# Moving weight splits ahead of square sums at layer 1's and the mixer's output blocks, and behind the last head's minima

### What does this kernel compute?

```python
def layer_odd(x, norm_g, w_in, b_f, w_out):
    ...
    y = jnp.concatenate([o_c.reshape(bsz, S, C_W), o_d.reshape(bsz, S, D_W)], axis=-1)
    return x + (y * jax.nn.silu(gate)) @ w_out
...
def second_block(...):
        u = rmsnorm_2(h, ff1_pre_g[i])
        h = h + 0.5 * rmsnorm_2(swiglu(u, ff1_w_gate[i], ff1_w_up[i], ff1_w_down[i]), ff1_post_g[i])
        u = rmsnorm_2(h, mix_pre_g[i])
        z = u @ w_in[i]
        ...
        o_attn = nsa_attention(q, k_cmp, heads(zvc, G), k_sel, heads(zvs, G), k_win, heads(zvw, G), gates, ...)
        o_rec = rglru_block(zx, zy, ...)
        o = jnp.concatenate([rmsnorm_2(o_attn, attn_out_g[i]), rmsnorm_2(o_rec, rec_out_g[i])], axis=-1)
        h = h + rmsnorm_2(o @ w_out[i], mix_post_g[i])
```

### What does the change do?

Three places change, and no arithmetic does. On ScalarE and VectorE, at the last unit of the mixer's first two output blocks, the split that the next step would have made is made before the drain (its square sums on ScalarE, its gain product on VectorE), and the next step then makes none. On ScalarE, in layer 1's third output block, one more unit is split before the square sums of the first residual block. On VectorE, in the mixer's heads, the split at head 46 is taken out: the two last splits now stand after the copy of the last head's probabilities and after its `write_out`, so the last head's minima are formed ahead of both.

```diff
@@ ScalarE, advance @@
 
                 for _ in range(n):
                     u = at[0]
-                    if not held:
+                    if not held and u != end_unit[MIX_OUT + 1]:
                         split_next(u + PARTS)
                     b, place = block_of[u]
                     if place == len(blocks[b][4]) - 1:
+                        if b == MIX_OUT + 1:
+                            split_next(u + 1 + PARTS)
                         drain(b)
                     at[0] += 1
 
@@ ScalarE, layer 1's third output block @@
                 act.wait_ge(res_gained, j + 1)
                 squares(res_block(j), next_ssq, j)
 
+            advance(1)
             for j in range(2):
                 advance(1)
                 last_gain(j)
-            advance(2)
+            advance(1)
 
@@ VectorE, mixer_heads @@
             def mixer_heads():
-                split_at = (33, 35, 36, 39, 40, 42, 46)
+                split_at = (33, 35, 36, 39, 40, 42)
                 u = first_unit[MIX_Q2] + PARTS
                 for n in range(32, 48):
                     ...
                 copy_probs(47)
                 split_next(u)
                 dve.wait_ge(made["attn_squared"], 2)
                 V.tensor_scalar(attn_base, attn_ssq[:, :, 0], EPS, None, ALU.add).then_inc(made["attn_based"], 1)
                 write_out(47)
-                at[0] = u + 1 - PARTS
+                split_next(u + 1)
+                at[0] = u + 2 - PARTS
```

### What does the profiler show before the change?

How to read it: one execution, slowest core, us unless ns; L and a number is a source line. 1 busy time by engine, 2 the same in 40 slices (tenths; PEclk the granted TensorE clock), 3 DMA queues, 4 the chain that set the end, 5 groups by cost and what they waited for, 6 DMA issues and landing times.

```text
span 2885.9 us, 33340 instructions
## 1 busy us (share of the span) xinstructions
PE 2863.2 (99%) x13556; PEld 2392.6 (83%) x13556; DVE 1724.6 (60%) x1640; ACT 1297.4 (45%) x1347; POOL 14.4 (0%) x20
## 2 busy tenths in 40 slices
PE   8999999999999999999999999999999999999998
PEld 7878888888898888888888888888888888888887
DVE  5469856455565655555555677676755555555575
ACT  5344545454544533333333455545533334333354
POOL 0000000000000000000000000000000000000000
PEclk9999999999999999999999999999999999999999
DMA  6545355555445555555555557543655555555554
GB/s 237 197 156 194 117 180 188 190 176 174 153 154 192 202 189 190 190 192 192 191 192 190 189 171 244 174 150 118 225 189 189 190 190 187 190 191 192 193 180 153
DMA packets 275839, 530.60 MB, mean 184 GB/s; under 512 B 8736, under 2 KB 32432, under 8 KB 275104
## 3 DMA queue, kind: packets, MB, share of 16 engines
q1 hardware_dynamic: 274992, 527.21, 54.5%
q0 software_dynamic: 752, 2.04, 0.2%
HBM read 527.12 MB, written 2.10 MB: 183 GB/s over the span
## 4 chain that ended last, share of the span: by engine, by line
PE 94%; ACT 2%; DVE 2%; issue 1%; DMA 1%; SPq 0%; DVEq 0%; ACTq 0%
PE ps L682 28%; PE ps L683 28%; PE ps L685 27%; PE ps L691 1%; ACT w_hi L1368 1%; PE ps L877 1%; DVE w_lo L2000 1%; PE ps L710 1%; PE ps L778 1%; PE ps L711 1%; PE ps L715 1%; PE ps L864 1%; PE ps L897 1%; PE ps L908 0%; PE ps L909 0%
## 5 line engine op out<-in xcount | busy, mean ns | idle before, releaser
L2000 DVE TENSOR_TENSOR w_lo<-raw,w_hi 128x2048 fp32r<-128x2048 f32 (+3 forms) x506 | 1126.9, 2231 | 720.9 <-ACT w_hi L1368 719.1
L1368 ACT ACTIVATE w_hi<-raw 128x2048 fp32r<-128x2048 f32 (+3 forms) x506 | 943.4, 1868 | 982.1 <-DMA raw<-in_ff_w_down 321.0
L682 PE MATMUL ps<-w_hi,x_hi 128*128 128x512 f32 (+4 forms) x3168 | 1230.3, 388 | 4.3 <-ACT x_hi L1544 2.6
L683 PE MATMUL ps<-w_lo,x_hi 128*128 128x512 f32 (+4 forms) x3168 | 1218.2, 385 | 0.0
L685 PE MATMUL ps<-w_hi,x_lo 128*128 128x512 f32 (+3 forms) x2944 | 1131.3, 384 | 0.0
L682 PEld LDWEIGHTS ps<-w_hi,x_hi 128*128 128x128 f32 x3168 | 595.2, 188 | 123.3 <-issue 4.7
L683 PEld LDWEIGHTS ps<-w_lo,x_hi 128*128 128x128 f32 x3168 | 595.6, 188 | 113.0
L685 PEld LDWEIGHTS ps<-w_hi,x_lo 128*128 128x128 f32 x2944 | 552.7, 188 | 108.3
L682 PE MATMUL ps<-w_hi,h_hi 128*128 128x512 f32 x640 | 249.2, 389 | 0.0
L683 PE MATMUL ps<-w_lo,h_hi 128*128 128x512 f32 x640 | 249.1, 389 | 0.0
L685 PE MATMUL ps<-w_hi,h_lo 128*128 128x512 f32 x640 | 249.0, 389 | 0.0
(11 more groups left out here) (331 smaller groups left out, 1582.8 us busy)
## 6 DMA issues: line engine op xcount, KB each, us to landing
raw<-in_w_in SPq DMA_DIRECT2D x139, 1024.0 KB, 4.9
raw<-in_ff_w_gate SPq DMA_DIRECT2D x88, 1024.0 KB, 5.0
raw<-in_ff_w_up SPq DMA_DIRECT2D x88, 1024.0 KB, 5.0
raw<-in_ff_w_down SPq DMA_DIRECT2D x88, 1024.0 KB, 5.1
raw<-in_w_out SPq DMA_DIRECT2D x45, 1024.0 KB, 5.1
raw<-in_w_ple_gate SPq DMA_DIRECT2D x16, 1024.0 KB, 5.1
raw<-in_w_in SPq DMA_DIRECT2D x8, 696.0 KB, 4.4
raw<-in_w_in SPq DMA_DIRECT2D x8, 520.0 KB, 3.8
```

The costliest lines, as they stand in the source:

```text
L682: nc.tensor.matmul(o, x[0][:, k0 + c, s], hi[:, c, 0:width], start=first and c == 0, stop=False)
L683: nc.tensor.matmul(o, x[0][:, k0 + c, s], lo[:, c, 0:width], start=False, stop=False)
L1368: nc.scalar.activation(landed_part(w_hi, u, j), landed_part(raw, u, j), ACT.Copy).then_inc(hi_ready, 1)
L2000: V.tensor_tensor(landed_part(w_lo, u, j), landed_part(raw, u, j), landed_part(w_hi, u, j).bitcast(F32), ALU.subtract).then_inc(parts_read ...
```

### What were the times without the change?

| | |
|---|---|
| median of three runs | 2887.14 us (2886.27 to 2887.92) |
| the profiled execution's own time | 2887.72 us |
| its span | 2885.9 us |
| PE (matmul) busy | 2863.2 us, 99% |
| DVE busy | 1724.6 us, 60% |
| ACT busy | 1297.4 us, 45% |
| DMA queue 1, share of 16 engines | 54.5% |
| granted TensorE clock, mean | 0.999 |

### What was predicted before the run?

The prediction took TensorE, its matmuls busy 99% of the span, to bound the kernel. It summed +2.7 + 0.7 - 0.5 to about +2.9 us, forecasting 2889.9 us, with a range of 2887.2 to 2892.0 us.

### Did it help?

The edit hardly moved the run time (+0.15%).

| | before | after |
|---|---|---|
| median of 22 runs | 2887.05 us (2886.26 to 2889.21) | 2891.0 us (2888.81 to 2893.87) |
| ratio | | 1.0015, 95% interval 1.0009 to 1.0021 |
| profiled execution, its span | 2885.9 us | 2890.8 us |
| PE busy | 2863.2 us | 2865.4 us |
| granted clock, 1972 to 1981 us | 1.00 throughout | 1.00, then 0.59 and 0.56, then 1.00 |

The change costs 3.95 us by the medians, 0.14%: inside 0.2% of the time before, and slower beyond the measurement's uncertainty.

A forecast was written before the change was run, and what follows sets the result against it.

The forecast's parts named there:

- the reorderings ahead of square sums: At layer 1's and the mixer's output blocks: both moves together gain 0.5 us, part of 1.3 us of waits.
- the earlier minima: At the mixer's last head: minima some 1.4 us earlier, ending TensorE's 0.72 us wait, a gain of 0.7 to 0.9 us.
- transposes, copy and split come to lie in series: At the mixer's last head, ahead of the half unit: it starts 2.7 us later, the minima's gain already counted.
- the last split, behind the last write-out: At the mixer's last head: this split waits for the write-out's scaling, near 1979.3 us; TensorE may stand another 0.7 us.
- a slowdown above 0.2%: At the attention norm: late last split holds reciprocals and scaled rows, TensorE stands 3 us more, 2893.0 us; chance 0.07.
- The sum was +2.9 us: Whole kernel: +2.7 us half unit delay, +0.7 us last split, -0.5 us reorderings, about +2.9 us.
- the outcome held likeliest: Whole kernel: time within 0.2% of before, chance 0.91; faster by over 0.2% had 0.02, slower 0.07.

### Why was the prediction right, and which of its steps were off?

The main cause of the loss: VectorE's split of a weight unit was moved behind the copy of the last head's probabilities, which itself needs TensorE's transposes, while TensorE takes that very unit up straight after those transposes. TensorE therefore stands 3.53 us where the split used to be done 3.9 us ahead, and on top of that most of its next twelve matmuls run at half clock (the granted clock averages 0.59 and 0.56 over the next 4 us), 0.43 us apart instead of 0.23. With the third edit undone, both splits back where they stood, the kernel took 2885.93 us, against 2891.0 us with it.

The stretch of TensorE's program from the transposes of head 46 to the attention norm's first transposes grew from 14.02 to 19.21 us. The runs divide the 5.19 us:

- 0.84 us is the second stand, at the last split behind the last write-out: with that split moved ahead of the write-out the stretch was 18.37 us.
- 1.59 us is the half clock: with the stand filled with 14 matmuls of no use, and the half unit starting just as late, the stretch was 17.62 us.
- 2.76 us remain for the first stand itself, after the earlier transposes are counted. Directly, the half unit starts 4.01 us after the last transposes instead of 0.31, and the transposes come about 0.9 us earlier: 3.70 - 0.89 = 2.81 us.

Against these, the moves ahead of square sums gain 0.47 us at layer 1 and 0.54 us at the mixer's outputs. The sum is 5.19 - 1.01 = +4.2 us, and the medians give +3.95 us.

Point by point:

- That the reorderings ahead of square sums can win only little, because TensorE waits for `w_lo` for just 1.3 us in the whole program: right in kind, and undersized. (The 1.3 us are not all such waits: those at L710, first products too, come to another 0.6 us in two waits, near 1676 and 2044 us, away from both places.) The forecast was 0.5 us for both, a part of those 1.3 us; the wait rows at the two places say 0.2 and 0.3 us, and the stretches in the traces give 1.0 us. A stand costs more than its row, and the kernel before shows how, at the mixer's output blocks (timeline of before, TensorE's matmul rows):

```profile
2012.07 0.39 PE L683 MATMUL ps<-w_lo,x_hi 128*128 128x512 f32 x1
2012.30 0.39 PE L685 MATMUL ps<-w_hi,x_lo 128*128 128x512 f32 x1
2012.97 0.47 PE L682 MATMUL ps<-w_hi,x_hi 128*128 128x512 f32 x1 [0.29 <-DVE w_lo L2000]
2013.28 0.40 PE L683 MATMUL ps<-w_lo,x_hi 128*128 128x512 f32 x1
2013.51 0.40 PE L685 MATMUL ps<-w_hi,x_lo 128*128 128x512 f32 x1
```

  Matmuls start 0.23 us apart but each record is 0.39 us long, and the idle time is counted from a record's end. From 2012.30 to 2012.97 is 0.67 us, 0.44 more than the pace, of which the row calls 0.29 a wait; the next start comes after 0.31 us instead of 0.23, which makes 0.52 us.
- That the earlier minima take away TensorE's wait of 0.72 us for the last head's exponents: right. The transposes follow the mixing before them at once in the changed kernel.
- That transposes, copy and split come to lie in series ahead of the half unit, and delay it by 2.7 us net: right, 2.8 us.
- That the last split, behind the last write-out, makes TensorE stand once more for 0.7 us: right; the row says 0.54 us, and undoing it gave 0.84. The write-out's scaling ended at 1981.2 us and not near 1979.3, as the half clock held TensorE's mixing of the last head as well.
- That a slowdown above 0.2% could come from late reciprocals holding the attention norm's transposes: it did not happen. The reciprocals were late (1983.28 us), but TensorE had a half unit to do, and the transposes followed it without a gap (timeline of after):

```profile
1983.28 0.22 DVE L2826 RECIPROCAL st<-st 128x1 f32<-128x1 f32 x2
...
1986.04 0.39 PE L685 MATMUL ps<-w_hi,x_lo 128*128 128x512 f32 x1
...
1986.27 0.93 PE L1298 MATMUL ps<-ident,scaled 128*128 128x128 f32 x7
```

- The sum was +2.9 us, to 2889.9 us (on the 2887.14 us of before it is 2890.0); measured +3.95 us and 2891.0 us, inside the forecast range of 2887.2 to 2892.0 us and within 0.2%, the outcome held likeliest. The missed step is a term that the sum did not have: most of the matmuls behind the stand of 3.5 us ran at half clock, 1.6 us. The undersized gain of the reorderings (1.0 instead of 0.5 us) hid a third of that miss; that part of the agreement is luck.

### What carries over to other kernels?

Before a piece of work is moved on an engine's program, look up who takes its result and when: a split that ends 3.9 us ahead of its reader has room, but not behind an instruction that waits for the reader's own engine, since then the whole chain of copy and split lies bare. Where TensorE must stand for some microseconds, expect that the matmuls behind it may be slow, and add them to the price: 1.6 us here behind 3.53 us; and the better place is the one where the work runs beside TensorE's matmuls (between the last head's minima and the copy the split cost 0.65 us; behind the copy it cost 4.35 us, 18.37 less 14.02, with the last split ahead of the last write-out in both). Price a stand of TensorE by the distance of matmul starts, not by its wait row: here the rows said 0.2, 0.29 and 0.54 us, and removing the stands gave 0.47, 0.54 and 0.84 us.

### What did the runs show of the hardware that was not expected?

- A single stand of 3.53 us, in a program whose TensorE is busy 99% of the time, was followed by a granted clock of 0.59 and 0.56 on average over 4 us, and of 0.50, the lower level of 1.2 GHz, from 1976 to 1978 us; there matmuls of 512 columns started 0.43 us apart, against 0.23 us before and after. The same stand, in the kernel with the last split moved forward, was followed by a clock of 0.50 from 1975 to 1977 us. Behind stands of 1.34 us and 0.31 us, in two other kernels, the clock stayed at 1.00. Twelve matmuls took 4.42 us instead of 2.85. The Trainium skill's "TensorE: Matmul & The Clock Gate", section "Wait — 56ns, not 53.3ns?", gives 426.7 ns from start to start at 512 columns on the half-rate clock and 215.7 ns on the full one. The trace agrees with the first, and at full clock it shows 0.23 us, more than the section's figure; here the measured one counts.
- Matmuls of no use can be worth their place: with 14 of them in the 3.53 us stand the clock stayed at 1.00, and the stretch around it was 17.62 instead of 19.21 us.
- Near 1668 us, where TensorE's busy time is 8.0 of 10 us in the kernel before and after alike, TensorE stands 1.71 us for an input. Behind that same stand the granted clock fell to 0.83 on average over 10 us in two of six profiles (0.53 from 1668 to 1671 us in the changed kernel) and stayed at 1.00 in the others, 1.1 us apart. So a stand of 1.71 us, too, can be followed by the lower clock; what decides it there was not tried.
